# Expert weight reload in two parts, and an earlier fourth ring slot, in a two-layer hybrid trunk with 32 experts

**Trace summary.** The page is one execution under the profiler, slowest core; times in us unless marked ns, Lnnn a source line. Parts: engine busy times, 40 slices in busy tenths (PEclk is TensorE's granted clock), DMA queues, the critical chain, the costliest instruction groups (busy, mean ns, idle before and its releaser), DMA issues. The chain is left out here.

```text
span 1472.4 us, 16596 instructions
## 1 busy us (share of the span) xinstructions
PE 1201.2 (82%) x5340; PEld 672.9 (46%) x5340; DVE 556.6 (38%) x1147; ACT 447.5 (30%) x1080; POOL 378.4 (26%) x484
## 2 busy tenths in 40 slices
PE   5589999999986877887529899999899687787882
PEld 4474454457763323332228644445577532332330
DVE  5235773349333121111164367533581412111123
ACT  3113453352121232232232144534420123232230
POOL 4432000027302323222236120000361032322321
PEclk9799999999977999999959999999999689999996
DMA  6440310130244999999562211101402579999994
GB/s 191 134 105 0 115 37 22 58 115 19 85 189 174 413 409 409 408 406 398 195 227 90 58 57 58 58 5 54 133 0 101 214 279 410 412 410 408 408 372 183
DMA packets 90010, 287.62 MB, mean 195 GB/s; under 512 B 16957, under 2 KB 22164, under 8 KB 80720
## 3 DMA queue, kind: packets, MB, share of 16 engines
q1 hardware_dynamic: 74384, 263.35, 47.1%
q0 software_dynamic: 10880, 16.82, 3.1%
q10 hardware_dynamic: 4672, 6.53, 1.3%
HBM read 280.88 MB, written 24.64 MB: 207 GB/s over the span
## 5 line engine op out<-in xcount | busy, mean ns | idle before, releaser
L1158 PE MATMUL bank<-ring,xeT 128*64 128x512 f32 x1024 | 250.5, 633 | 90.0 <-DMA ring<-w_exp_down_dram 86.9
L901 PE MATMUL bank<-hT,ring 128*128 128x512 f32 x512 | 253.4, 603 | 2.4 <-ACT gate_tanh L571 1.6
L1158 PEld LDWEIGHTS bank<-ring,xeT 128*64 128x64 f32 x1024 | 82.9, 144 | 254.2 <-issue 254.2
L1586 DVE TENSOR_TENSOR gu<-bank,gu_half 64x512 f32<-64x512 f32 x64 | 43.7, 683 | 402.0 <-ACT gu_half L736 402.0
L1177 PE MATMUL bank<-ring,heT 128*64 128x512 f32 x512 | 124.0, 605 | 6.1 <-ACT heT L746 2.2
L736 ACT ACTIVATE gu_half<-bank 64x512 f32<-64x512 f32 x64 | 38.0, 594 | 298.2 <-PE bank L1158 298.2
L1658 POOL TENSOR_TENSOR w_oab_lo<-ring,w_oab_hi 128x512 fp32r<-128x512 f32 x32 | 46.2, 1465 | 301.2 <-ACT w_oab_hi L661 301.2
L901 PEld LDWEIGHTS bank<-hT,ring 128*128 128x128 f32 x512 | 84.0, 191 | 64.1 <-issue 58.6
L1676 POOL DMA_INDIRECT gathered<-h_rows,cur_gather x72 | 75.5, 1048 | 61.6 <-POOL cur_gather L1673 61.6
L1684 POOL DMA_INDIRECT y_rows<-y_expert,cur_scatter x64 | 65.7, 1027 | 56.6 <-POOL cur_scatter L1681 55.8
L1386 DVE TENSOR_REDUCE unit_stats<-bank 128x1 f32<-128x128 f32 (+3 forms) x64 | 31.5, 492 | 125.2 <-PE bank L960 125.2
(11 more groups left out here) (195 smaller groups left out, 2033.2 us busy)
## 6 DMA issues: line engine op xcount, KB each, us to landing
ring<-w_exp_gate_dram SPq DMA_DIRECT2D x64, 1024.0 KB, 10.3
ring<-w_exp_up_dram SPq DMA_DIRECT2D x64, 1024.0 KB, 12.3
ring<-w_exp_down_dram SPq DMA_DIRECT2D x64, 1024.0 KB, 16.9
ring<-w_in_dram SPq DMA_DIRECT2D x12, 2048.0 KB, 7.9
ring<-w_o_dram SPq DMA_DIRECT2D x4, 2048.0 KB, 11.7
y_loaded<-y_rows SPq DMA_DIRECT2D x8, 1024.0 KB, 7.8
ring<-w_oa_dram SPq DMA_DIRECT2D x4, 1024.0 KB, 9.7
ring<-w_ob_dram SPq DMA_DIRECT2D x2, 2048.0 KB, 8.1
```

The lines of the kernel that those rows point to most:

```text
L901: ins = pe.matmul(b[:, :], w[:, k, col:col + P], hT[:, k, :], start=k == 0, stop=k == KD - 1)
L1158: ins = pe.matmul(bank[2 + j % 2][n * SLOTS:(n + 1) * SLOTS, :], xeT[:, j % 2, c, n * SLOTS:(n + 1) * SLOTS], w[:, n * 4 + c], start=c == ...
```

**Timings so far.**

- Time, median of 3 runs: 1472.02 us (1470.78 to 1473.1)
- Profiled execution: its own time / its span: 1474.07 us / 1472.4 us
- PE busy: 1201.2 us (82%)
- PEld busy: 672.9 us (46%)
- DVE / ACT / POOL busy: 556.6 / 447.5 / 378.4 us
- HBM read / written: 280.88 MB / 24.64 MB, 207 GB/s over the span
- `gate_up` matmuls (L1158): 250.5 us busy, x1024; idle before them 90.0 us, 86.9 of it until a `w_exp_down` load landed
- `down` matmuls (L1177): 124.0 us busy, x512; idle before them 6.1 us

**Computes.**

```python
SEQ, D_MODEL, DEPTH = 512, 1024, 2          # all in float32
N_EXPERTS, TOP_K, D_EXPERT = 32, 2, 256     # 4 groups of 8 experts

def reference(x, ...):
    for l in range(DEPTH):
        x = x + mixer_block(x, ...)          # windowed GQA + MLA, gated merge, @ w_o
        x = x + hier_moe(rmsnorm(x, ffn_norm[l]), ...)
    return x

def hier_moe(h, w_rg, b_rg, w_re, b_re, w_gate, w_up, w_down):
    # top-1 group, then top-2 experts in it; weights, expert per token
    ...
    def expert_block(args):
        xb, e = args
        return (jax.nn.silu(xb @ w_gate[e]) * (xb @ w_up[e])) @ w_down[e]
    yr = lax.map(expert_block, (xr, blk_exp))
    # rows are weighted and summed back per token
    ...
```

**Modification.** The reload of a slot becomes two loads with a semaphore each. Gate and up are issued when `gate_up` of the slot's expert has run (`gu`), down when its `down` has run (`yp`); the queue alternates between them in the order in which TensorE sets these semaphores. `gate_up` waits for gate and up alone, and `down` waits for its own part. In the first turn the fourth slot is no longer held until the first gather has landed. The code for later rounds (more than 64 tokens for an expert) is changed in the same way.

```diff
-        wload = [sem(f"expert_loaded{j}") for j in range(UNROLL)]
+        wgu_ld = [sem(f"expert_gate_up{j}") for j in range(UNROLL)]
+        wdn_ld = [sem(f"expert_down{j}") for j in range(UNROLL)]
...
-                    def load_expert(e, j):
+                    def load_gate_up(e, j):
                         o = EXP_OFF[j]
                         for k, w in enumerate((w_gate, w_up)):
                             sp.dma_start(ring[:, o + 2048 * k:o + 2048 * (k + 1)].rearrange("p (n c) -> p n c", n=2),
-                                         w[l, e].rearrange("(n p j) f -> p n (j f)", n=2, j=4)).then_inc(wload[j], 16)
+                                         w[l, e].rearrange("(n p j) f -> p n (j f)", n=2, j=4)).then_inc(wgu_ld[j], 16)
+
+                    def load_down(e, j):
+                        o = EXP_OFF[j]
                         sp.dma_start(ring[:, o + 4096:o + 6144],
-                                     w_down[l, e].rearrange("(p k) n -> p (k n)", k=2)).then_inc(wload[j], 16)
+                                     w_down[l, e].rearrange("(p k) n -> p (k n)", k=2)).then_inc(wdn_ld[j], 16)
 
                     def turns(rnd):
...
-                                if j == 3:
-                                    sp.wait_ge(gdma[0], 16)
                             else:
-                                sp.wait_ge(yp, rnd * EXP + j + 1)
-                            load_expert(j, j)
-                        with sp.Fori(1, TURNS) as i:
-                            for j in range(UNROLL):
-
-                                sp.wait_ge(yp, rnd * EXP + i * UNROLL + j + 1)
-                                load_expert(i * UNROLL + j, j)
+                                sp.wait_ge(yp, rnd * EXP + CREDIT)
+                            load_gate_up(j, j)
+                            load_down(j, j)
+
+                        def again(i, j):
+                            sp.wait_ge(gu, rnd * EXP + (i - 1) * UNROLL + j + 1 + CREDIT)
+                            load_gate_up(i * UNROLL + j, j)
+
+                        def down_again(i, j):
+                            sp.wait_ge(yp, rnd * EXP + (i - 1) * UNROLL + j + 1 + CREDIT)
+                            load_down(i * UNROLL + j, j)
+
+                        again(1, 0)
+                        with sp.Fori(1, TURNS - 1) as i:
+                            for j in range(1, UNROLL):
+                                again(i, j)
+                                down_again(i, j - 1)
+                            again(i + 1, 0)
+                            down_again(i, UNROLL - 1)
+                        for j in range(1, UNROLL):
+                            again(TURNS - 1, j)
+                            down_again(TURNS - 1, j - 1)
+                        down_again(TURNS - 1, UNROLL - 1)
...
-                            pe.wait_ge(wload[j], 48 * (rnd * TURNS + i + 1))
+                            pe.wait_ge(wgu_ld[j], 32 * (rnd * TURNS + i + 1))
...
-                        def down(v, j):
+                        def down(i, v, j):
+                            pe.wait_ge(wdn_ld[j], 16 * (rnd * TURNS + i + 1))
```

More of the change, by code:

```diff
@@ L1190, in turn @@
                                 if some:
-                                    down(before, (j - 1) % UNROLL)
+                                    down(i if j else i - 1, before, (j - 1) % UNROLL)
                         x_T(FIRST, 0)
@@ L1197, in turns @@
                         h_T((rnd + 1) * EXP, UNROLL - 1)
-                        down((rnd + 1) * EXP, UNROLL - 1)
+                        down(TURNS - 1, (rnd + 1) * EXP, UNROLL - 1)
                     most = pe.value_load(cmax[0:1, 0:1], min_val=0, max_val=T)
```

**Effect.** New time over old: 0.9828, so faster.

The time fell from 1472.56 us to 1447.92 us (medians of 4 runs each; 1446.47 to 1449.55 after). The ratio is 0.9828 with a 95% interval of 0.9815 to 0.9841. The profiled execution took 1447.07 us and its span is 1445.3 us; the one before took 1474.07 us, so the two traces lie 27.0 us apart, somewhat more than the medians. The work is the same: 287.62 MB over DMA and 5340 matmul records before and after, PE busy 1201.2 us before and 1195.6 us after. What fell is the idle time ahead of the `gate_up` matmuls, and the releaser is now the last of gate and up.

The account below looks back on a forecast made before the run. Weight loads were taken to bound the expert stretches; 8.2 us at the start plus about 3.5 us at the tail made 11.7 us per layer, 23 us for two, so 1472 - 23 = 1449 us, range 1441 to 1458 us.

Parts of the forecast that it names:

- what bounds the kernel: Stretch of experts: weight loads bound it, DMA engines fully busy at 410 GB/s from 500 to 600 us while PE stalls.
- both mechanisms: Each expert stretch: reloads begin 8.2 us sooner, and the tail on TensorE after the last landing shrinks by about 3.5 us.
- The start: Start of each layer's expert stretch: gate and up reloaded from the first gate_up's end, 8.2 us sooner, closing the DMA hole.
- The end: End of each stretch: one or two 2.6 us parts land behind gate and up; last gate_up about 2.6 to 5 us earlier.
- the condition on the fourth slot: Before the first reload: earlier start counts only if the fourth slot's 3.1 MB (7.7 us) are out of the way.
- The risk that was named: Before each layer's experts: fourth slot's load delays the first gather by most of 7.7 us; any slowdown given 0.02.
- The 1476 us: Whole kernel's time if the first gather is delayed in each layer and down's new wait takes the tail's gain.

**Why the prediction was right, and where it was not.**

The forecast was 1449 us, made of 8.2 us at the start and about 3.5 us at the end of each of the two expert stretches. The time was 1447.92 us. It was right on what bounds the kernel and on both mechanisms. The start's size was right, the end's was under-sized, and one of its conditions was wrong.

**The main cause** is the earlier beginning of the reloads. While the experts run, the DMA engines are saturated (from 500 to 600 us 410 GB/s before, 411 GB/s after) and TensorE waits for weights; so the stretch ends when the 28 reloads of a layer have passed, counted from when they begin. Before, the first one was issued at 474.0 us, after the first expert's `down`, and the traffic rested around 470 to 475 us. With gate and up issued once the first `gate_up` is done, it is issued at 465.3 us. From its issue to the last landing the reloads took 241.6 us before and 241.5 us after, and 239.2 and 239.4 us in the second layer: the same stretch of traffic, begun sooner. This is shown, not only argued: with the first four reloads of each layer put back behind `down`, and all others left in their new places, the kernel took 1463.44 us, which is 15.5 us of the 24.6 us gained. With only these four early and all others late it took 1452.43 us, against 1468.0 us with all of them late: 15.6 us by the same piece of code. The other 9 us of the gain come from the end of the stretches.

**The start was forecast at 8.2 us per layer**, the time between the first `gate_up`'s end and the first reload's issue. That time fell from 8.2 to 0.2 us in both layers, 8.1 us each before rounding. By the medians of the two pairs above it is 15.5 and 15.6 us for both layers, 7.8 us each.

**The end was forecast at about 3.5 us per layer**, from one or two parts of 1 MB that land behind what the last `gate_up` needs. This term was under-sized. The last `gate_up` started 0.2 and 0.3 us after the last landing before and starts 4.7 us ahead of it after, in both layers: 4.9 and 5.0 us. About half comes from the separate waits: with whole reloads after `down` but separate waits, it started 2.2 and 2.3 us ahead. The other half comes from the order in which gate and up of the next expert precede down of this one: with only the first four reloads of a layer late and this order in all others, it started 4.7 us ahead too. By the medians the end is 4.6 us for both layers by the separate waits (1472.56 to 1468.0 us) and 4.5 us by the order of the later reloads (1452.43 to 1447.92 us).

**That the sum came so close to the measured 24.6 us (23 us forecast) is luck in part.** By these steps the change is worth about 13 us per layer, 26 us in all, against 11.7 us per layer forecast. In the two traces the layers gave 12.0 and 11.4 us from the start of the first `gate_up` to the end of the last `down`, because the first `gate_up` was 1.0 and 1.2 us longer in the trace after (6.27 and 6.61 us against 5.24 and 5.37 us), at a lower mean granted clock (0.58 and 0.55 against 0.69 and 0.67). Its length varies from 4.98 to 6.61 us over the traces, with no order by kernel. The work outside the two stretches is the same and took 3.7 us less in the trace after. Neither difference was followed up, and what they do to the medians is open.

**The step that failed is the condition on the fourth slot.** The forecast said that the start's gain counts only if the fourth slot's 3.1 MB are out of the way before, that is, if they move into the idle time ahead of the first gather. With the two-part reload alone and the fourth slot still filled after the first gather, the kernel took 1449.96 us, nearly the whole gain of the 1447.92 us. The fourth slot's load then fills the engines from 460 to 468 us, and the first reload, issued at 465.0 us, stands in the queue when it ends. A hole is closed by a transfer that is queued before the hole begins; that an earlier transfer has been moved out of its neighbourhood adds little. The early fourth slot alone gave a ratio of 1.0001 (0.9992 to 1.0011): without an early reload it only lengthens the rest. The same number of bytes moved into idle time is worth nothing when what follows them waits for something else.

**The risk that was named did not come.** The fourth slot's load could have delayed the first gather. In the trace of the kernel after, the traffic is full up to 450 us and down to a share of 0.23 in the next 5 us; the first gather is issued at 453.31 us and its transpose starts at 456.98 us, 3.7 us later, against 455.23 us and 458.61 us, 3.4 us, before. The 1476 us given for this case also does not follow from its terms: gathers later by 7.7 us per layer, against reloads sooner by 8.2 us and no gain at the end, make about 1471 us.

**The parts of the change need each other.** With the early two-part reload but `gate_up` waiting for its down part too, the kernel took 1465.12 us, 17 us more than the whole change. The queue holds gate and up of the next expert ahead of this expert's down, so this wait covers three parts more, and the last two experts ran one after the other when all the weights were there. Early issue without separate waits gave 8 us and separate waits without early issue 5 us (1465.12 and 1468.0 us, against 1473.25 us for the kernel before, measured beside them), together 13 us; both at once gave 24.6 us.

**What to carry to other kernels.**

When loads bound a loop over a ring of buffers, look at the first reload: here each stretch ended earlier by nearly as much as this one was issued earlier, and the steady state did not change. With the fourth slot's load still moving when the first reload was asked for, the reloads took 1.3 us longer in the first layer, so part of such a gain is lost where there is no rest to fill. Release each part of a buffer when its own last reader is done, and let each reader wait for its part alone; doing only the first lost two thirds of the gain here, since the order in the queue changes with it. A load moved into idle time gains nothing by itself if the next load waits for something else.

**What the runs showed of the hardware.**

The issue of a load can become slow when much is queued. From 500 to 700 us the SyncE queue's issue of a down part, and of an up part too, took 0.42 us before. After, a down part's took 3.4 us in the median (0.84 to 4.68), an up part's 3.1 us (0.48 to 4.17). Timeline of the SyncE queue, kernel after:

```profile
600.45 1.25 SPq L453 DMA_DIRECT2D ring<-w_exp_gate_dram  x1
601.79 3.24 SPq L453 DMA_DIRECT2D ring<-w_exp_up_dram  x1
605.12 4.34 SPq L458 DMA_DIRECT2D ring<-w_exp_down_dram  x1
```

The three together take 8.8 us there, as long as one expert takes (the `gate_up`s around them start at 599.94 and 608.78 us), and still the traffic stayed at 411 GB/s. With only the first four reloads early the longest of these issues at 600 to 640 us was 1.75 us, and in the kernel before 0.42 us. With the two-part order kept but `gate_up` waiting for both parts, no issue from 500 to 700 us took longer than 0.77 us; there a down part landed 18.4 us after its issue in the median, against 22.4 us in the whole change. So the slow issue went along with the deeper queue and not with the order. The reloads took no longer for it (241.5 us against 241.6 us); the next issue on the queue had to wait for it each time (the three above start one after the other), so other work behind such an issue would be held up.

At the end of a stretch the traffic also faded more slowly than before. Windows of the kernel after, and then of the kernel before:

```profile
690.00:694.00 4.00, 2.47 (x13) 0.91 (x11) 1.52 (x3) 2.04 (x5) 0.18 (x1) 1.00 1.02 405
694.00:698.00 4.00, 3.65 (x17) 1.32 (x17) 0.00 (x0) 0.00 (x0) 2.27 (x3) 1.00 0.83 343
698.00:702.00 4.00, 2.87 (x15) 1.31 (x14) 1.52 (x3) 2.37 (x5) 0.15 (x1) 1.00 0.49 198
```

```profile
704.00:708.00 4.00, 2.20 (x11) 0.68 (x12) 1.45 (x3) 1.64 (x4) 0.18 (x1) 1.00 1.05 416
708.00:712.00 4.00, 4.00 (x20) 1.65 (x19) 0.00 (x0) 0.47 (x1) 2.27 (x3) 1.00 0.54 214
712.00:716.00 4.00, 2.54 (x14) 0.93 (x14) 1.52 (x3) 1.90 (x5) 0.18 (x1) 1.00 0.09 38
```

The share drops from 1.02 over 0.83 and 0.49, and the last `gate_up` still waits until 702.11 us. It looks as if some engines had finished while others still moved its weights. Before, the same `gate_up` waited until 715.81 us with a share of 0.09 in its last 4 us. The Trainium skill, "DMA: Bandwidth & Descriptors", section "Why a DMA increments its semaphore by 16 and not by 1", says that the engines of one transfer finish independently and that only the full count means that all has landed; the two fades agree with that. Why the fade is longer after the change was not tried.
